# Two raw weight buffers instead of three, and a ninth split cell for the quarter products

## The chip, the cores and the metric

One core of a Trainium2 chip runs the whole kernel as one program. The metric is the device time of one execution in microseconds (us); all later numbers are in that unit unless they say ns.

## The reference

Two blocks of two layers each, over 512 tokens of width 1024, all in float32. The first block's layers mix tokens by retention, by a sparse attention over 128 chosen keys, and by dilated attention, and end in an MLP of width 4096. The second block has one layer with forgetting attention and pooling and one with a gated linear recurrence, each followed by a gated FFN of width 2816. The part that matters here is the MLP of the first block, which runs twice:

```
h = rms_norm(x, mlp_norm_w)
return x + jnp.square(jax.nn.relu(h @ w_up)) @ w_down
```

with `w_up` 1024 x 4096 and `w_down` 4096 x 1024 in each of the two layers.

## The kernel before

**Weights.** Every product of float32 operands is made of three TensorE passes over float32r parts: high by high, high by low, low by high. So each weight tile goes through four steps. SyncE loads a slot (up to 512 rows by 512 columns, 1 MB) into one of three raw buffers (`load_slots`, lines 326 and 323). ScalarE writes the high part (`rows_hi` line 337, `stream_hi` line 353, `units_hi` line 377). GpSimd writes raw less high, the low part (`stream_lo`, line 414 for rows and line 409 for units). TensorE multiplies (`group_tiles` line 452, `passes` line 485). The slots have one order for the whole program, and each engine goes through them in that order, each with its own other work between, in an order written out by hand. Semaphores count how far each has come: `loaded0` to `loaded2` one for each raw buffer, `hi_split`, `lo_split`.

**The ring.** The raw buffer of slot s is number s modulo `RING`. `load_slots` starts the load of slot s once the low parts of slot s - `RING` are all written:

```
if s >= RING:
    sp.wait_ge(sems["lo_split"], st.slots[s - RING].split)
```

**The MLP.** The hidden width is cut into eight pieces of 512. Piece 0 is a plain product. Pieces j = 1 to 7 (`CH1` - 1 of them) go by `quarter_tiles`, a fast scheme with seven products instead of eight for a 2 x 2 blocking, for each of two slots. A unit is one of the seven: 512 x 128 weights, 12 matmuls of 128x256. Four of the seven units of a slot (`SUMS` = 1, 2, 3, 5) are sums or differences of weight quarters that VectorE makes first (`units_sum`, line 395), each in the place where its low part will stand; the second sum reads the first, the fourth the second. So `stream_lo` overwrites unit 1 only when two sums are done, unit 2 when four are, unit 3 when three are, unit 5 when four are. The parts of a unit lie in a cell; there are eight cells (`u_cells`), taken in turn, and a cell is free for a new unit when TensorE has used the old one.

In the stream the slots of a round j are: `ua` and `ua + 1` (the quarter slots of piece j), `ua + 2` and `ua + 3` (`w_down` of piece j - 1), then `ua + 4` and `ua + 5`, the quarter slots of the next piece. TensorE runs the 14 units of piece j and then the down products of piece j - 1. Between them it needs partial sums back from the others. In each slot, ahead of its fifth unit (n == 4) it waits for a copy of the first product, which ScalarE makes, and ahead of the sixth and seventh for additions that VectorE makes (`middle`, lines 1942 to 1946, which starts from that copy):

```
if n == 4:
    pe.wait_ge(*at("p1_copied", n_u + i + 1))
```

`p1_copy(j, i)` (line 1686) is the copy for slot i of round j. ScalarE's order of a round j >= 2 stands in lines 1723 to 1739: units 1 to 6 of `ua + 1` with the first copy between, four rows of `ua + 2`, the second copy, four rows of `ua + 3`, then the squares of the hidden values (`squared`) and the units of the next piece. VectorE's order stands in lines 2000 to 2016.

**The other stages.** The products of the mixers and of the gated FFN take their slots through `stream_hi` and up to six pairs of split buffers, in bursts.

Of the kernel before, what the change touches and what calls it, by code (L numbers as in the profile page):

```python
# [8 lines left out]
F32R = mybir.dt.float32r  # L9
# [3 lines left out]
P = 128  # L13
# [18 lines left out]
C_DSAQ, C_CKV, C_QIDX, C_KIDX, C_WIDX = 1024, 1280, 1408, 1920, 1984  # L32
C_DIL = 1992
KT = 4
RING, WPAIR = 3, 2
BANKS = 8
HALF = 4
REGION = 61568


UNITS = 7
# [69 lines left out]
def build(nc, a, out):  # L111
    ctx = ExitStack()
    with ctx:
        top, end = [640], [229368]
        t_off = {}

        def place(name, shape, dt=F32, where=None):
            size = int(np.prod(shape[1:])) * 4
            off = where
            if where is None:  # L120
                off = top[0]
                top[0] += -(-size // 32) * 32
                assert top[0] <= end[0], (name, top[0])
            t = nc.alloc_sbuf_tensor_at(name, shape, dt, offset=off)
            t_off[name] = off
            return t

        def two(t):
            return t[:].rearrange("p (b t) -> p b t", b=2)

        h_hi, h_lo = place("h_hi", [P, DB, S], F32R), place("h_lo", [P, DB, S], F32R)
        hid_hi, hid_lo = place("hid_hi", [P, DB, S], F32R), place("hid_lo", [P, DB, S], F32R)
        w_hi = [place(f"w_hi{i}", [P, KT, 512], F32R) for i in range(WPAIR)]
        w_lo = [place(f"w_lo{i}", [P, KT, 512], F32R) for i in range(WPAIR)]
        tab = place("tab", [P, T_SHARED])
        sq_both = place("sq_both", [P, 2, S])
        tmp_both = place("tmp_both", [P, 2, S])
        region, region_end = top[0], top[0] + REGION
        top[0] = region_end
# [14 lines left out]
        pT_more = place("pT_more", [P, S])  # L154
        stat = place("stat", [P, 4 * P])
# [5 lines left out]
        acc_at = region + 32768 + 4192  # L161
# [17 lines left out]
        def more_cell(name, i, off_hi, off_lo):  # L179
            cell_hi[name, i] = place(f"c_hi_{name}{i}", [P, 512], F32R, where=off_hi)[:]  # L180
            cell_lo[name, i] = place(f"c_lo_{name}{i}", [P, 512], F32R, where=off_lo)[:]
            cell_f[name, i] = place(f"c_f_{name}{i}", [P, 512], where=off_lo)[:]

        for i in range(7):
            more_cell("more", i, region_end - 4096 * (i + 1), region_end - 4096 * i - 2048)
        more_cell("more", 7, t_off["pT_more"], t_off["stat"])
        for i in range(8):
            more_cell("t", i, region + 2048 * i, region + 16384 + 2048 * i)
        assert region + 32768 <= region_end - 7 * 4096 and acc_at + 16384 <= region_end
        u_cells = [("more", i) for i in range(8)]  # L190
        u_q = [two(t) for t in (tmp[0][:], tmp[1][:], sq[0][:], sq[1][:])]
        u0_q = [tmp[1], sq[0], sq[1]]
        u_p1, u_p16 = two(p_more), two(rs2)
# [9 lines left out]
        ps = ctx.enter_context(nc.psum_tensor("ps", [P, BANKS, 512], F32))  # L203

        names = (
            "loaded0 loaded1 loaded2 hi_split lo_split slot_used bank_ready bank_free consts vecs x_in0 x_in1 x_in2 x_in3 table late wf_in eps_set "
            "sq_ready sq_used xq_ready xq_used ssq_done ln_done rstd_ready rs_mid both_ready h_hi_done h_lo_done dve_link act_link pool_link pad_zero "
            "relu_ready hid_sq hid_hi_done hid_lo_done v_ready q_high q_low kk_high kk_low k_high k_low kv_high dq_high dq_low sel_done lfr_zero f_high f_low idx_relu idx_ready idx_used kv_up kv_out ckv_in ckv_n "
            "rot_in ret_swap decay_in ret_sin ret_cos ret_rotd ret_s ret_p ret_o head_w col_T col_ready "
# [119 lines left out]
        def rows_hi(act, s, k0, k1):  # L329

            slot, r = st.slots[s], s % RING
            if k0 == 0:
                act.wait_ge(sems[f"loaded{r}"], slot.landed)
            for k in range(k0, k1):
                if slot.free[k] is not None:
                    act.wait_ge(sems[slot.free[k][0]], slot.free[k][1])
                act.activation(slot.hi(k)[:, 0:slot.width], raw[r][:, k, 0:slot.width], ACT.Copy).then_inc(
                    sems["hi_split"], 1)
            st.hi_at = s + 1
# [17 lines left out]
        def quarter(s, i, j):  # L357

            return raw_u[s % RING][:, 4 * j:4 * j + 4, P * i:P * i + P]

        def unit(t):
            return t.rearrange("p (k c) -> p k c", k=4)

        def units_hi(act, s, i0, i1):

            slot = st.slots[s]
            if i0 == 0:
                act.wait_ge(sems[f"loaded{s % RING}"], slot.landed)
            for i in range(i0, i1):
                if slot.free[i] is not None:  # L370
                    act.wait_ge(sems[slot.free[i][0]], slot.free[i][1])
                if i in SUMS:
                    act.wait_ge(sems["sum_done"], slot.sum0 + SUMS.index(i) + 1)
                    of = unit(cell_f[slot.cells[i]])
                else:
                    of = quarter(s, *SINGLE[i])
                act.activation(unit(slot.hi(i)), of, ACT.Copy).then_inc(sems["hi_split"], 1)  # L377
            st.hi_at = s + 1

        def units_sum(dve, s, n0, n1):  # L380

            slot = st.slots[s]
            if n0 == 0:
                dve.wait_ge(sems[f"loaded{s % RING}"], slot.landed)
            s1, s2, s3, s4 = (unit(cell_f[slot.cells[i]]) for i in SUMS)
            w11, w12, w21, w22 = (quarter(s, i, j) for i in range(2) for j in range(2))
            for n in range(n0, n1):
                i = SUMS[n]
                if slot.free[i] is not None:
                    dve.wait_ge(sems[slot.free[i][0]], slot.free[i][1])  # L390
                if n in (1, 3):
                    dve.wait_ge(sems["sum_done"], slot.sum0 + (n + 1) // 2)
                o, p, q, op = ((s1, w21, w22, ALU.add), (s2, s1, w11, ALU.subtract), (s3, w11, w21, ALU.subtract),
                               (s4, w12, s2, ALU.subtract))[n]
                sg["sum_done"].by(dve.tensor_tensor(o, p, q, op))  # L395
# [770 lines left out]
        CH1, CH2 = D_FF // 512, D_FF2 // 512  # L1166
# [218 lines left out]
        def first_layer(block, L):  # L1385
# [12 lines left out]
            def u_slot(j):  # L1398
                return st.groups[pl.up[j]].first
# [185 lines left out]
            def _(act):  # L1585
# [98 lines left out]
                def p1_copy(j, i):  # L1684
                    act.wait_ge(sems["unit_used"], st.slots[u_slot(j) + i].unit0 + 1)
                    sg["p1_copied"].by(act.activation(u_p1[:, i, :],
                                                      ps[:, HALF * st.groups[pl.up[j]].half, 256 * i:256 * i + 256], ACT.Copy))
# [17 lines left out]
                ua = u_slot(1)  # L1705
# [17 lines left out]
                for j in range(1, CH1):  # L1723
                    ua = u_slot(j)
                    if j >= 2:
                        units_hi(act, ua + 1, 1, 2)
                        p1_copy(j, 0)
                        units_hi(act, ua + 1, 2, 7)
                    rows_hi(act, ua + 2, 0, 4)
                    if j >= 2:  # L1730
                        p1_copy(j, 1)
                    rows_hi(act, ua + 3, 0, 4)
                    for n in range(4):
                        squared(j, n)
                    if j < CH1 - 1:
                        units_hi(act, ua + 4, 0, 7)
                        units_hi(act, ua + 5, 0, 1)
                    else:
                        stream_hi(act, nxt.s0 + 2)
                for k in range(DB):  # L1740
# [3 lines left out]
            def _(dve):  # L1744
# [118 lines left out]
                def add_out(g, m, b):  # L1863
                    dve.wait_ge(sems["bank_ready"], HALF * g + m + 1)
                    sg["bank_free"].by(dve.tensor_tensor(x[:, b, :], x[:, b, :], ps[:, HALF * st.groups[g].half + m, :],  # L1865
                                                         ALU.add))
# [107 lines left out]
                ua = u_slot(1)  # L1974
# [25 lines left out]
                for j in range(1, CH1):  # L2000
                    ua = u_slot(j)
                    if j >= 2:
                        for m in range(4):
                            add_out(pl.down[j - 2][1], m, 4 + m)
                        units_sum(dve, ua + 1, 0, 2)
                        units_sum(dve, ua + 1, 2, 3)
                        middle(j, 0)
                        units_sum(dve, ua + 1, 3, 4)
                        middle(j, 1)
                    ends(j)  # L2010
                    if j < CH1 - 1:
                        units_sum(dve, ua + 4, 0, 4)
                    for n in range(4):
                        quad_low(j, n)
                    for m in range(4):
                        add_out(pl.down[j - 1][0], m, m)
                for m in range(4):
                    add_out(pl.down[CH1 - 2][1], m, 4 + m)
                for b in range(DB):
# [611 lines left out]
```

## Time and profile before

| | us |
|---|---|
| median of 3 runs | 2395.11 |
| the runs | 2391.58, 2395.11, 2395.20 |
| the profiled execution | 2391.58 |
| its span, first to last instruction | 2389.8 |
| TensorE busy (matmul) | 2341.5 |
| GpSimd busy | 1229.2 |
| VectorE busy | 1347.5 |
| ScalarE busy | 1047.3 |

The page of the profile names the engines PE (TensorE matmul), PEld (TensorE weight load), DVE (VectorE), ACT (ScalarE), POOL (GpSimd) and SP (SyncE). A row of the timeline has the start, the time until the end of the last instruction in it, engine, line, operation, output and inputs, and how many instructions it merges; in brackets stands how long the engine was idle before it, and what released it.

### The profile page before, as it was taken

What the parts mean: (1) busy time and instruction counts of PE and PEld (TensorE: products, weight loads), DVE (VectorE), ACT (ScalarE), POOL (GpSimd) and SP (SyncE); (2) the same over time, 40 slices, a digit from 0 to 9 for tenths busy, and PEclk for the clock granted to TensorE, in tenths of its full rate; (3) what the DMA queues carried; (4) which work ended last, traced back from release to release, by engine and by line L of the source; (5) the groups of instructions that cost most, each with busy time, mean ns of one, the idle gap of its engine ahead of it and who ended that gap; (6) DMA issues with size and microseconds to landing.
All of it is one profiled execution on the core that took longest, in us unless ns stands there. A gap on an engine that the chain in (4) does not pass through costs nothing.

```text
span 2389.8 us, 32547 instructions
## 1 busy us (share of the span) xinstructions
PE 2341.5 (98%) x12840; PEld 1929.5 (81%) x12840; DVE 1347.5 (56%) x2210; ACT 1047.3 (44%) x1654; POOL 1229.2 (51%) x915
## 2 busy tenths in 40 slices
PE   8999999999999999999999999999999999999997
PEld 6777688989877767898988769888889779888887
DVE  4687587675548866867665446322225768322224
ACT  5345573444343456553444455322224485322223
POOL 4435277786543253787783453554454334554442
PEclk9999999999999999999999999999999999999999
DMA  5213123232322131233232212322332312322331
GB/s 187 75 62 107 36 88 106 91 105 89 106 89 71 56 113 54 88 107 106 89 123 88 85 36 62 115 88 88 106 106 89 106 53 80 115 89 88 105 106 36
DMA packets 153975, 214.58 MB, mean 90 GB/s; under 512 B 7776, under 2 KB 94944, under 8 KB 153568
## 3 DMA queue, kind: packets, MB, share of 16 engines
q1 hardware_dynamic: 153824, 212.51, 27.3%
q8 instruction: 102, 1.67, 0.3%
q14 instruction: 49, 0.40, 0.1%
HBM read 208.30 MB, written 2.10 MB: 88 GB/s over the span
## 4 chain that ended last, share of the span: by engine, by line
PE 86%; DVE 5%; ACT 4%; POOL 3%; issue 2%; SPq 0%; DMA 0%; ACTq 0%; DVEq 0%; POOLq 0%
PE ps L452 64%; PE ps L485 13%; POOL w_lo L414 2%; PE ps L1024 2%; PE ps L1005 2%; PE ps L1047 1%; PE ps L2185 1%; PE ps L1499 1%; DVE h_lo L748 1%; DVE x L871 1%; DVE tmp_both L866 1%; PE ps L1537 1%; ACT w_hi L353 0%; PE ps L1546 0%; ACT L672 0%
## 5 line engine op out<-in xcount | busy, mean ns | idle before, releaser
L414 POOL TENSOR_TENSOR w_lo<-raw,w_hi 128x512 fp32r<-128x512 f32 (+1 forms) x648 | 859.6, 1365 | 982.4 <-ACT w_hi L353 977.1
L452 PE MATMUL ps<-h_hi,w_hi 128*128 128x512 f32 (+1 forms) x1248 | 507.4, 407 | 10.5 <-POOL w_lo L414 10.4
L452 PE MATMUL ps<-h_hi,w_lo 128*128 128x512 f32 (+1 forms) x1248 | 487.4, 391 | 0.0
L452 PE MATMUL ps<-h_lo,w_hi 128*128 128x512 f32 (+1 forms) x1248 | 487.2, 390 | 0.0
L452 PE MATMUL ps<-hid_hi,w_hi 128*128 128x512 f32 x928 | 366.9, 395 | 10.3 <-POOL w_lo L414 4.8
L452 PE MATMUL ps<-hid_hi,w_lo 128*128 128x512 f32 x928 | 361.5, 390 | 0.0
L452 PE MATMUL ps<-hid_lo,w_hi 128*128 128x512 f32 x928 | 361.4, 389 | 0.0
L353 ACT ACTIVATE w_hi<-raw 128x2048 fp32r<-128x2048 f32 (+2 forms) x145 | 246.3, 1724 | 172.9 <-PE ps L452 110.8
L452 PEld LDWEIGHTS ps<-h_hi,w_hi 128*128 128x128 f32 (+1 forms) x1248 | 234.5, 188 | 72.4 <-issue 18.0
L452 PEld LDWEIGHTS ps<-h_hi,w_lo 128*128 128x128 f32 (+1 forms) x1248 | 233.8, 187 | 51.5 <-issue 0.2
L452 PEld LDWEIGHTS ps<-h_lo,w_hi 128*128 128x128 f32 (+1 forms) x1248 | 234.3, 188 | 50.7 <-issue 5.5
L409 POOL TENSOR_TENSOR c_lo_more<-c_f_more,c_hi_more 128x512 fp32r<-128x512 f32 x112 | 171.7, 1548 | 120.7 <-DVE c_f_more L395 112.6
L452 PEld LDWEIGHTS ps<-hid_hi,w_hi 128*128 128x128 f32 x928 | 174.4, 188 | 52.9 <-POOL w_lo L414 8.3
L452 PEld LDWEIGHTS ps<-hid_hi,w_lo 128*128 128x128 f32 x928 | 174.2, 188 | 36.7
L452 PEld LDWEIGHTS ps<-hid_lo,w_hi 128*128 128x128 f32 x928 | 174.3, 188 | 35.1 <-issue 1.0
L377 ACT ACTIVATE c_hi_more<-c_f_more 128x512 fp32r<-128x512 f32 x112 | 70.5, 631 | 240.5 <-DVE c_f_more L395 238.9
L969 DVE TENSOR_TENSOR tmp_both<-ps,rstd 128x512 f32<-128x512 f32 x48 | 33.0, 690 | 248.2 <-PE ps L452 248.1
L2330 ACT ACTIVATE tmp_both<-tmp_both 128x512 f32<-128x512 f32 x44 | 27.6, 631 | 267.7 <-DVE tmp_both L969 266.4
L1865 DVE TENSOR_TENSOR x<-x,ps 128x512 f32<-128x512 f32 x160 | 102.3, 679 | 75.3 <-PE ps L452 75.3
L1130 ACT ACTIVATE p<-p,stat 128x128 f32<-128x128 f32 (+3 forms) x128 | 71.8, 561 | 136.8 <-DVE stat L1092 136.6
L485 PE MATMUL ps<-t_hi,c_lo_more 128*128 128x256 f32 x448 | 126.5, 282 | 0.0
L485 PE MATMUL ps<-t_lo,c_hi_more 128*128 128x256 f32 x448 | 126.3, 282 | 0.0
(355 smaller groups left out, 4524.6 us busy)
## 6 DMA issues: line engine op xcount, KB each, us to landing
raw<-in_w_down SPq DMA_DIRECT2D x32, 1024.0 KB, 4.9
raw_u<-in_w_up SPq DMA_DIRECT2D x28, 1024.0 KB, 5.2
raw<-in_ffn_w_gate SPq DMA_DIRECT2D x44, 512.0 KB, 3.8
raw<-in_ffn_w_up SPq DMA_DIRECT2D x44, 512.0 KB, 4.7
raw<-in_w_in SPq DMA_DIRECT2D x20, 1024.0 KB, 5.0
raw<-in_ffn_w_down SPq DMA_DIRECT2D x20, 1024.0 KB, 4.9
raw<-in_w_out SPq DMA_DIRECT2D x8, 1024.0 KB, 6.4
raw<-in_ev_w_in SPq DMA_DIRECT2D x8, 1024.0 KB, 5.1
```

Of the source, the lines that this page charges most:

```text
L353: act.activation(w_hi[slot.buf][:, k:k + n, 0:slot.width], raw[r][:, k:k + n, 0:slot.width], ACT.Copy).then_inc(sems["hi_split"], n)
L377: act.activation(unit(slot.hi(i)), of, ACT.Copy).then_inc(sems["hi_split"], 1)
L409: pool.tensor_tensor(unit(slot.lo(k)), of, unit(slot.hi(k)).bitcast(F32), ALU.subtract).then_inc(sems["lo_split"], 1)
L414: pool.tensor_tensor(slot.lo(k)[:, 0:slot.width], raw[r][:, k, 0:slot.width], slot.hi(k)[:, 0:slot.width].bitcast(F32), ALU.subtract).then ...
L452: mm = pe.matmul(o, lh, rh, start=first and q == 0, stop=last and q == 2, skip_group_check=True)
L485: mm = pe.matmul(o, lh, rh, start=first and q == 0, stop=last and q == 2, skip_group_check=True)
L969: sg["bank_free"].by(dve.tensor_tensor(o, src, rstd[:, 0:width], ALU.mult))
L1005: mm = pe.matmul(ps[:, e, 0:n], a_q[rows, j, q], a_k[rows, kb, 0:n], start=c == 0, stop=last)
L1024: mm = pe.transpose(ps[:, 2, kb * P:(kb + 1) * P], p_t[i % self.PB][:, kb * P:(kb + 1) * P], ident)
L1130: sg["p_ready"].by(act.activation(p_t[i % self.PB][:, 0:w], p_t[i % self.PB][:, 0:w], ACT.Exp, bias=sn[:, i:i + 1], scale=SCALE, accum_out ...
L1865: sg["bank_free"].by(dve.tensor_tensor(x[:, b, :], x[:, b, :], ps[:, HALF * st.groups[g].half + m, :], ALU.add))
L2330: sg["relu_ready"].by(act.activation(tmp[m][:], tmp[m][:], ACT.Silu))
```

## The change

`RING` goes from 3 to 2, so there are two raw buffers and a load waits for the slot two before it. The pairs of split buffers that were counted by `WPAIR` are counted by `RING`, which leaves them two. The 8 KB for each partition that this frees go to a ninth cell of 4 KB (`u_cells` from 8 to 9), to a larger scratch area for DMA descriptors (512 to 1024 bytes, so every tensor starts 512 bytes later), and the rest to the region's size (`REGION`).

In the rounds of the MLP the order moves by one unit and three rows. ScalarE splits the second unit of `ua + 1` already at the end of the round before; the second copy of a round, `p1_copy(j, 1)`, which stood between the rows of `ua + 2` and those of `ua + 3`, now stands behind three of the four rows of `ua + 3`. VectorE makes the first sum of `ua + 1` at the end of the round before.

```diff
-RING, WPAIR = 3, 2
+RING = 2
...
-REGION = 61568
+REGION = 69248
...
-        top, end = [640], [229368]
+        top, end = [1152], [229368]
...
-        w_hi = [place(f"w_hi{i}", [P, KT, 512], F32R) for i in range(WPAIR)]
-        w_lo = [place(f"w_lo{i}", [P, KT, 512], F32R) for i in range(WPAIR)]
+        w_hi = [place(f"w_hi{i}", [P, KT, 512], F32R) for i in range(RING)]
+        w_lo = [place(f"w_lo{i}", [P, KT, 512], F32R) for i in range(RING)]
...
-        for i in range(7):
+        for i in range(8):
             more_cell("more", i, region_end - 4096 * (i + 1), region_end - 4096 * i - 2048)
-        more_cell("more", 7, t_off["pT_more"], t_off["stat"])
+        more_cell("more", 8, t_off["pT_more"], t_off["stat"])
...
-        u_cells = [("more", i) for i in range(8)]
+        u_cells = [("more", i) for i in range(9)]
...
                 for j in range(1, CH1):
                     ua = u_slot(j)
                     if j >= 2:
-                        units_hi(act, ua + 1, 1, 2)
+                        units_hi(act, ua + 1, 2, 3)
                         p1_copy(j, 0)
-                        units_hi(act, ua + 1, 2, 7)
+                        units_hi(act, ua + 1, 3, 7)
                     rows_hi(act, ua + 2, 0, 4)
+                    rows_hi(act, ua + 3, 0, 3)
                     if j >= 2:
                         p1_copy(j, 1)
-                    rows_hi(act, ua + 3, 0, 4)
+                    rows_hi(act, ua + 3, 3, 4)
                     for n in range(4):
                         squared(j, n)
                     if j < CH1 - 1:
                         units_hi(act, ua + 4, 0, 7)
-                        units_hi(act, ua + 5, 0, 1)
+                        units_hi(act, ua + 5, 0, 2)
...
-                        units_sum(dve, ua + 1, 0, 2)
-                        units_sum(dve, ua + 1, 2, 3)
+                        units_sum(dve, ua + 1, 1, 3)
                         middle(j, 0)
                         units_sum(dve, ua + 1, 3, 4)
                         middle(j, 1)
...
                     for m in range(4):
                         add_out(pl.down[j - 1][0], m, m)
+                    if j < CH1 - 1:
+                        units_sum(dve, ua + 5, 0, 1)
...
-    nc = bacc.Bacc("TRN2", target_bir_lowering=False, num_devices=1, dynamic_dma_scratch_size=512)
+    nc = bacc.Bacc("TRN2", target_bir_lowering=False, num_devices=1, dynamic_dma_scratch_size=1024)
```

## Rows read from the trace of the kernel before

**Rows 1.** The page, part 1: busy time of each engine.

```profile
PE 2341.5 (98%) x12840; PEld 1929.5 (81%) x12840; DVE 1347.5 (56%) x2210; ACT 1047.3 (44%) x1654; POOL 1229.2 (51%) x915
```

**Rows 2.** Waits of TensorE: total us, times, longest.

```profile
PE ps L452 <- POOL w_lo L414: 15.3, 19, 7.8
```

**Rows 3.** Stretch of the first MLP: length, busy PE, PEld, DVE, ACT, POOL.

```profile
312.00:603.00 291.00, 288.39 (x1824) 261.36 (x1823) 211.93 (x228) 137.19 (x241) 227.44 (x152) 1.00 0.30 98
```

**Rows 4.** Timeline, TensorE, round j = 3: first matmuls of A0 and B4.

```profile
414.50 0.29 PE L485 MATMUL ps<-h_hi,c_hi_more 128*128 128x256 f32 x1
...
430.23 0.29 PE L485 MATMUL ps<-h_hi,c_hi_more 128*128 128x256 f32 x1
```

**Rows 5.** Timeline, ScalarE, the same round: rows of `ua + 2`, second copy.

```profile
423.85 2.18 ACT L337 ACTIVATE w_hi<-raw 128x512 fp32r<-128x512 f32 x4
426.16 0.38 ACT L1686 ACTIVATE p_more<-ps 128x256 f32<-128x256 f32 x1
```

**Rows 6.** Timeline, GpSimd, the same round: low parts of B1, B2 and B3, C.

```profile
418.43 1.29 POOL L409 TENSOR_TENSOR c_lo_more<-c_f_more,c_hi_more 128x512 fp32r<-128x512 f32 x1 [6.20 <-DVE c_f_more L395]
422.73 2.54 POOL L409 TENSOR_TENSOR c_lo_more<-c_f_more,c_hi_more 128x512 fp32r<-128x512 f32 x2 [3.01 <-DVE c_f_more L395]
...
428.98 5.47 POOL L414 TENSOR_TENSOR w_lo<-raw,w_hi 128x512 fp32r<-128x512 f32 x4
```

**Rows 7.** Timeline, VectorE, the same round: first sum, last addition of `middle`, fourth sum.

```profile
416.22 0.69 DVE L395 TENSOR_TENSOR c_f_more<-raw_u 128x512 f32<-128x512 f32 x1 [0.83 <-PE ps L485]
...
421.09 0.42 DVE L1946 TENSOR_TENSOR tmp_both<-tmp_both,ps 128x256 f32<-128x256 f32 x1
421.89 0.69 DVE L395 TENSOR_TENSOR c_f_more<-raw_u,c_f_more 128x512 f32<-128x512 f32 x1 [0.39 <-PE ps L485]
```

**Rows 8.** Timeline, SyncE, the same round.

```profile
411.00 0.37 SPq L326 DMA_DIRECT2D raw<-in_w_down  x1
429.05 5.80 SPq L323 DMA_DIRECT2D raw_u<-in_w_up  x2
```

**Rows 9.** The page, part 6: issues, KB each, median us to landing.

```profile
raw<-in_w_down SPq DMA_DIRECT2D x32, 1024.0 KB, 4.9
```

**Rows 10.** Timeline of TensorE; stretches (granted clock third from the end).

```profile
1410.31 1.83 PE L2167 MATMUL ps<-u,pw 128*128 128x512 f32 x2 [2.58 <-POOL u L2115]
...
2378.17 1.03 PE L654 MATMUL ps<-sq_both,tab 128*128 128x256 f32 x4
...
1410.60:1414.00 3.40, 3.40 (x14) 1.65 (x13) 1.50 (x5) 0.89 (x2) 3.40 (x3) 0.50 0.00 0
...
2383.00:2386.00 3.00, 0.00 (x0) 0.00 (x0) 2.79 (x6) 0.00 (x0) 0.00 (x0) 0.57 0.48 169
```

**Rows 11.** Timeline, ScalarE, gated FFN.

```profile
1634.50 1.92 ACT L353 ACTIVATE w_hi<-raw 128x2048 fp32r<-128x2048 f32 x1 [6.60 <-DMA raw<-in_ffn_w_up]
```

**Rows 12.** Timeline, GpSimd, the same burst.

```profile
1624.38 20.06 POOL L414 TENSOR_TENSOR w_lo<-raw,w_hi 128x512 fp32r<-128x512 f32 x16 [11.71 <-ACT w_hi L353]
```

**Rows 13.** Timeline, TensorE: it comes to the third slot of that burst.

```profile
1652.25 0.39 PE L452 MATMUL ps<-h_hi,w_hi 128*128 128x512 f32 x1
```

**Rows 14.** Timeline, ScalarE, end of the first gated FFN.

```profile
1823.63 0.63 ACT L636 ACTIVATE ssum<-acc 128x512 f32<-128x512 f32 x1 [5.99 <-DVE acc L855]
```

**Rows 15.** Second gated layer: SyncE, landing of `wx`, first matmul with `wa`.

```profile
1875.57 0.37 SPq L326 DMA_DIRECT2D raw<-in_od_w_in  x1
...
wx<-in_od_w_x SPq DMA_DIRECT2D x1, 1024.0 KB, 10.1
...
1887.83 0.59 PE L2185 MATMUL ps<-xr,wa 128*128 128x512 f32 x1
```

**Rows 16.** Timeline, VectorE in round 1 and TensorE's first unit of round 2.

```profile
353.30 1.78 DVE L395 TENSOR_TENSOR c_f_more<-raw_u 128x512 f32<-128x512 f32 x1
...
366.92 4.26 DVE L1865 TENSOR_TENSOR x<-x,ps 128x512 f32<-128x512 f32 x7
...
372.74 0.29 PE L485 MATMUL ps<-h_hi,c_hi_more 128*128 128x256 f32 x1
```

More of the change, by code:

```diff
@@ L182, in more_cell @@
             cell_f[name, i] = place(f"c_f_{name}{i}", [P, 512], where=off_lo)[:]
-        for i in range(7):
+        for i in range(8):
             more_cell("more", i, region_end - 4096 * (i + 1), region_end - 4096 * i - 2048)
-        more_cell("more", 7, t_off["pT_more"], t_off["stat"])
+        more_cell("more", 8, t_off["pT_more"], t_off["stat"])
         for i in range(8):
             more_cell("t", i, region + 2048 * i, region + 16384 + 2048 * i)
-        assert region + 32768 <= region_end - 7 * 4096 and acc_at + 16384 <= region_end
-        u_cells = [("more", i) for i in range(8)]
+        assert region + 32768 <= region_end - 8 * 4096 and acc_at + 16384 <= region_end
+        u_cells = [("more", i) for i in range(9)]
         u_q = [two(t) for t in (tmp[0][:], tmp[1][:], sq[0][:], sq[1][:])]
@@ L205, in build @@
         names = (
-            "loaded0 loaded1 loaded2 hi_split lo_split slot_used bank_ready bank_free consts vecs x_in0 x_in1 x_in2 x_in3 table late wf_in eps_set "
+            "loaded0 loaded1 hi_split lo_split slot_used bank_ready bank_free consts vecs x_in0 x_in1 x_in2 x_in3 table late wf_in eps_set "
             "sq_ready sq_used xq_ready xq_used ssq_done ln_done rstd_ready rs_mid both_ready h_hi_done h_lo_done dve_link act_link pool_link pad_zero "
```

## The prediction

> **What bounds the kernel now.** The busy line of the page comes first: TensorE works for 2341.5 of 2389.8 us, so at most 48.3 us can be won and every new TensorE wait is paid in full [rows 1]. The waits of TensorE say where it does wait: 15.3 us in 19 waits on GpSimd's low parts of `group_tiles` (7.8 of it at the start); no row of that view names line 485, `passes`, which runs the quarter tiles that the change reorders [rows 2]. The MLP stage of the first layer by stretch says the same: 288.4 of 291 us busy [rows 3]. So this stage has next to nothing to give. What can be lost is seen by walking through one of its rounds, j = 3 of the first layer (410 to 456 us), engine by engine. Call its four slots A, B (the quarter slots `ua`, `ua+1`) and C, D (the rows of `w_down`, `ua+2`, `ua+3`), and their units A0 to A6, B0 to B6.
>
> TensorE begins A0 at 414.50 and B4, eleven units on, at 430.23 [rows 4]: 1.43 us a unit, so the down rows follow at 434.5. B4 (n == 4 in `quarter_tiles`) needs the second `p1_copy`, which ScalarE gives at 426.16, 0.38 us long, so 3.7 us early [rows 5]. Ahead of it ScalarE splits the four rows of C (2.18 us from 423.85), right behind it those of D. GpSimd takes B1 at 418.43, B2 to B6 in one run from 422.73, then C at 428.98 [rows 6]. VectorE makes the first of B's four sums at 416.22 and the fourth at 421.89 [rows 7]. SyncE issues D's load at 411.00, right as GpSimd ends A, and the next one at 429.05, as it ends B [rows 8]: with three raw buffers a load waits for the slot three before it. A 1 MB load of `w_down` lands 4.9 us after its issue [rows 9].
>
> **The ring of two.** Now the load of a slot waits for the low parts of the slot two before: D's for B's, not A's. B's low parts end only after TensorE is well into B. First, when do they end with nine cells instead of eight? A cell is reused nine units later, so B1 finds a free cell ahead of time, B2's is freed by A0, B5's by A3. GpSimd, however, may overwrite B1's sum only when the second sum exists, and B2's only when the fourth does (`stream_lo`, counts 2, 4, 3, 4). The second sum now comes where the first stood, 416.2; B1's low part follows at about 417.0. The fourth sum waits for A3 (414.50 + 4 x 1.43 = 420.2) and for the three additions of `middle(j, 0)`, the last of which waits for A3 too: 420.4 + 0.45, so the sum runs at 420.9 to 421.6 instead of 421.89 to 422.58. B2 to B6 then take their 6.3 us (428.98 less 422.73), to 427.9. The ninth cell wins 1.1 us on GpSimd, no more.
>
> D's load is issued at 427.9 and lands 4.9 us later, 432.8; ScalarE sees it at about 432.9. And here the third edit decides: `p1_copy(j, 1)` now stands behind `rows_hi(ua + 3, 0, 3)`, thus behind the wait for this load. Three rows at 0.53 us apart (four take 2.18 [rows 5]) bring it to 434.5, its end to 434.9; TensorE starts B4 at 435.0, not 430.2. That is a stall of 4.8 us. Behind it nothing is late again: the additions of `middle(j, 1)` (0.42 us each [rows 7]) fit beside B4, C is split and subtracted meanwhile, D's low parts end at about 438.5, long before TensorE needs D at 450. The next round starts 4.8 us late as a whole, with the same distances, so it does not heal. It holds for j = 2 to 7, as round 1 has its copies in other places: 6 in each of 2 layers, 12 x 4.8 = 57.6 us.
>
> The Trainium skill ("DMA: Bandwidth & Descriptors", Bandwidth, Measured) gives an estimate of 6.15 us for a transfer of 1 MB from HBM; the row of this trace says 4.9, and is for transfers issued from SyncE. With the page's figure each stall would be 6.0 us, and the forecast 15 us later.
>
> **The clock.** Gaps of this length also put TensorE's clock in question. In this trace it stood at 0.50 of full speed (1.2 instead of 2.4 GHz) from 1410.6 to 1414.0, behind a gap of 2.58 us that followed thin work; after the last matmuls, which end at 2379.2, its mean was 0.57 over 2383 to 2386, so it fell at about 2383.4, 4.2 us on [rows 10]. Both are shorter than a stall of 4.8 us. Bounds: nothing, or 3.4 us x 0.5 = 1.7 us at each stall. I take 1.2: it falls in nearly every stall, but part of the slow time lies in the gap itself. 12 x 1.2 = 14.4 us.
>
> **The ring in the other stages.** In the gated FFN four slots make one burst: ScalarE splits three of them and then waits 6.60 us for the fourth's load [rows 11], and GpSimd works through 16 rows without a pause, 1.25 us each [rows 12]. With two buffers the third slot's load waits for the end of the first (1624.38 + 4 x 1.25 = 1629.4), lands at 1634.6, and its low parts run from 1636.6 instead of 1634.4: 2.2 us late, the fourth slot's likewise. TensorE comes to the third slot's tiles at 1652.25 [rows 13], 12.8 us after its old end at 1639.5. So the cost is nothing; without this cover it would be 2.2 us a burst, about ten bursts over both layers. At the end of that FFN the same delays move ScalarE's fourth split of the boundary to 1820.7 to 1822.6; its next work comes at 1823.63 [rows 14], covered by 1.0 us. On SyncE the loads of `wa` and `wx` stand behind a load that now waits until 1875.5: they start 8.4 us later, and with 10.1 us to landing the second is there at 1886.6, before the first matmul that waits for both, 1887.83 [rows 15]; cover 1.2 us. If either cover fails, it costs 1 to 3 us once.
>
> One small term stays: round 2 starts from a load that now waits for C of round 1 (352.8), so VectorE's sums start at 358.0, not 353.30, and the bank additions behind them reach 372.1 instead of 366.92, with the bank of A0 free at 372.8, just after TensorE wants it (372.74) [rows 16]. I charge 0.5 us twice, 1 us.
>
> **Moved sums, a larger scratch.** One sum of B moves from the front of a round to the end of the one before, 0.69 to 1.78 us on VectorE [rows 7, 16], where VectorE waits for the last bank anyhow: nothing. The larger scratch only shifts addresses; the transfers are SyncE's, as in [rows 9]. Nothing.
>
> **Sum.** 57.6 + 14.4 + 1 = 73 us on the profiled execution's 2391.6 (span 2389.8 and 1.8 around it): 2464.6. The runs' median, 2395.1, lies 3.5 above this execution, so I say 2466.
>
> **Rivals.**
> (a) The stall without any clock loss: 2391.6 + 57.6 = 2449. For it speaks the full clock to 2383.4; against it the fall behind only 2.58 us. I count it to the same case, chance 0.25 within it.
> (b) Not slower: the ninth cell pulls the whole of B forward. If GpSimd were not held by the sums, B1 to B6 could run at 1.25 us behind the cells; B6's cell is freed by A4 at 421.7, and B could end at 423. D would land at 428.0, the copy end at 430.1, and B4 start in time. The stall is gone from the point where B's low parts end before 423.1. Then 2392 to 2395. Against it stand the counts 2 and 4, which already cost GpSimd 6.20 us and 3.01 us in this round [rows 6]. Chance 0.05. From there to a gain needs a TensorE wait to vanish, and the whole stage has 2.6 us of them [rows 3], 5.2 in both layers: 2387, chance 0.03.
> (c) The ring also bares TensorE in the FFN: ten bursts at 2.2 to 5 us, 22 to 50 us more, 2488 to 2515. Against it the cover of 10 us and more. Chance 0.07.
> (d) D lands sooner or the order heals within a few rounds, so that only the first stall of each layer counts: 2391.6 + 2 x 6 + 1 = 2405. Chance 0.05.
> The forecast with (a) keeps 0.80.
>
> **Range.** Low end: 4.0 us a stall with the clock full, 2391.6 + 48 = 2440. High end: 6.5 us a stall on the runs' upper base, 2395 + 78 = 2473, and 1.1 us more in each if the ninth cell wins nothing, 2487; with the small covers, 2490. A measurement here tells 0.2%, about 5 us, from no change. Faster 0.03, within it 0.05, slower 0.92.
>
> **What would show it.** Right: at line 485 in the waits of TensorE 12 waits near 4.8 us released by ScalarE's copy at 1686; that copy behind three rows of line 337; ScalarE waiting for `raw<-in_w_down`, which no row of before lists; D's load issued as B's last low part ends; the FFN's busy share unchanged; some half-speed stretches behind the stalls. Wrong, if B's low parts end 4.8 us earlier against A0 than before, if the load lands in under 1 us, or if waits on GpSimd appear in the FFN.

## The result, and the profile after

The changed kernel takes 2474.88 us (median of 4 runs, 2473.72 to 2476.83); the kernel before, beside it on the same chip, 2394.26 (4 runs, 2391.58 to 2395.2). The ratio is 1.0339 (95% interval 1.0322 to 1.0357): slower by 81 us; 2466 had been predicted. The profiled execution took 2473.49 us, its span is 2471.7, 81.9 longer than that of before.

The page's line of busy times, in the form of [rows 1]:

```profile
PE 2367.4 (96%) x12840; PEld 1953.7 (79%) x12840; DVE 1291.4 (52%) x2210; ACT 1044.0 (42%) x1654; POOL 1204.7 (49%) x915
```

The counts of instructions are those of before, and still TensorE is busy for 25.9 us more. So part of the loss is matmuls that take longer; 81.9 - 25.9 = 56.0 us is time in which it stands. The waits of TensorE name that part; the two longest totals (total us, times, longest) are:

```profile
PE ps L485 <- POOL w_lo L414: 55.9, 12, 5.0
PE ps L452 <- POOL w_lo L414: 14.9, 18, 7.8
```

The second is [rows 2] again. The first is new: 12 waits, 55.9 us, at the line that runs the quarter tiles, none elsewhere. The releaser named is GpSimd's low parts; the prediction had named ScalarE's copy, and experiments 1 and 3 decide between them.

Now round j = 3 of the first layer, engine by engine. TensorE starts A0 and then B4 (idle time before it in brackets), the counterpart of [rows 4]:

```profile
421.63 0.29 PE L485 MATMUL ps<-h_hi,c_hi_more 128*128 128x256 f32 x1
...
442.44 0.55 PE L485 MATMUL ps<-h_hi,c_hi_more 128*128 128x256 f32 x1 [4.85 <-POOL w_lo L414]
```

B4 comes 20.8 us after A0 instead of 15.7, and its first matmul takes 0.55 us, not 0.29. GpSimd's low parts of B1, of B2 and B3, and then of C (compare [rows 6]):

```profile
424.12 1.30 POOL L409 TENSOR_TENSOR c_lo_more<-c_f_more,c_hi_more 128x512 fp32r<-128x512 f32 x1 [7.79 <-DVE c_f_more L395]
428.83 2.55 POOL L409 TENSOR_TENSOR c_lo_more<-c_f_more,c_hi_more 128x512 fp32r<-128x512 f32 x2 [3.42 <-DVE c_f_more L395]
...
435.08 4.96 POOL L414 TENSOR_TENSOR w_lo<-raw,w_hi 128x512 fp32r<-128x512 f32 x4
```

B's low parts end at 435.08, 13.45 us after A0; before it was 428.98 - 414.50 = 14.48. That is the ninth cell's 1.0 us. SyncE then, where D's load was issued 3.5 us ahead of A0 in [rows 8]:

```profile
435.15 0.37 SPq L326 DMA_DIRECT2D raw<-in_w_down  x1
440.08 6.82 SPq L323 DMA_DIRECT2D raw_u<-in_w_up  x2
```

It is issued 13.5 us after A0, as B ends; the second row is the next load, which starts as C's low parts end. ScalarE, against [rows 5]:

```profile
440.36 1.67 ACT L337 ACTIVATE w_hi<-raw 128x512 fp32r<-128x512 f32 x3 [8.33 <-DMA raw<-in_w_down]
441.93 0.36 ACT L1686 ACTIVATE p_more<-ps 128x256 f32<-128x256 f32 x1
442.19 0.62 ACT L337 ACTIVATE w_hi<-raw 128x512 fp32r<-128x512 f32 x1
```

It waits 8.33 us for the load, splits three rows, makes the copy, which ends at 442.29, and TensorE starts 0.15 us later. The stretches behind this stall and behind that of round 2 show the rest (length; busy PE, PEld, DVE, ACT, POOL; the granted clock is third from the end, full speed is 1.00):

```profile
437.60:442.40 4.80, 0.00 (x0) 0.00 (x0) 0.07 (x1) 2.04 (x5) 3.79 (x5) 0.98 0.64 213
442.40:445.60 3.20, 3.16 (x15) 3.19 (x16) 3.08 (x5) 0.62 (x2) 3.20 (x3) 0.50 0.72 253
391.00:393.60 2.60, 0.00 (x0) 0.01 (x1) 0.10 (x1) 2.07 (x5) 1.88 (x3) 0.50 0.25 59
393.70:397.80 4.10, 4.10 (x19) 4.10 (x20) 3.42 (x5) 1.50 (x4) 3.97 (x3) 0.50 0.61 215
312.00:641.00 329.00, 298.60 (x1812) 270.60 (x1811) 186.90 (x225) 134.48 (x239) 221.60 (x155) 0.95 0.28 90
```

After all 12 stalls the matmuls run at 0.50. In five of them the low stretch lasts 3.4 us, in seven 6.8 us, and in all but one it began within the gap, as in the third row. Counting only what lies behind the restart, in stretches of 0.4 us, 2.8 to 6.2 us of each round run at half speed, 51 us in all. The last row is the first MLP [rows 3]: nearly the same work (1812 matmuls recorded against 1824) in 38 us more, TensorE 10.2 us longer busy with it, the granted clock 0.95 on average.

The other stages are as before. The gated FFN, stretch of the same work in both kernels, first before, then after:

```profile
1497.00:1815.50 318.50, 317.72 (x1399) 261.88 (x1398) 85.26 (x127) 88.96 (x84) 155.94 (x125) 1.00 0.31 101
```

```profile
1578.90:1897.40 318.50, 317.73 (x1399) 261.91 (x1398) 85.25 (x127) 89.49 (x84) 154.06 (x123) 1.00 0.31 99
```

### The profile page after: what moved, and what is told of

Its sections match the earlier page's. It is cut to its first block and busy times, and to the rows that moved or that the text cites. A ratio compares the mean times of both kernels' runs of the same rounds, so it can differ in the third digit from the quotient of the medians.

```text
span 2471.7 us, 32545 instructions
## 1 busy us (share of the span) xinstructions
PE 2367.4 (96%) x12840; PEld 1953.7 (79%) x12840; DVE 1291.4 (52%) x2210; ACT 1044.0 (42%) x1654; POOL 1204.7 (49%) x915
## 5 line engine op out<-in xcount | busy, mean ns | idle before, releaser
L414 POOL TENSOR_TENSOR w_lo<-raw,w_hi 128x512 fp32r<-128x512 f32 (+1 forms) x648 | 834.1, 1323 | 1002.7 <-ACT w_hi L353 987.7
L452 PE MATMUL ps<-h_hi,w_hi 128*128 128x512 f32 (+1 forms) x1248 | 507.4, 407 | 10.2 <-POOL w_lo L414 10.1
L452 PE MATMUL ps<-hid_hi,w_hi 128*128 128x512 f32 x928 | 366.9, 395 | 10.2 <-POOL w_lo L414 4.7
L485 PE MATMUL ps<-h_hi,c_hi_more 128*128 128x256 f32 x336 | 106.5, 317 | 55.9 <-POOL w_lo L414 55.9
L409 POOL TENSOR_TENSOR c_lo_more<-raw_u,c_hi_more 128x512 fp32r<-128x512 f32 x84 | 130.2, 1557 | 60.1 <-ACT c_hi_more L377 60.1
```

The source lines that it names most:

```text
L409: pool.tensor_tensor(unit(slot.lo(k)), of, unit(slot.hi(k)).bitcast(F32), ALU.subtract).then_inc(sems["lo_split"], 1)
L414: pool.tensor_tensor(slot.lo(k)[:, 0:slot.width], raw[r][:, k, 0:slot.width], slot.hi(k)[:, 0:slot.width].bitcast(F32), ALU.subtract).then ...
L452: mm = pe.matmul(o, lh, rh, start=first and q == 0, stop=last and q == 2, skip_group_check=True)
L485: mm = pe.matmul(o, lh, rh, start=first and q == 0, stop=last and q == 2, skip_group_check=True)
```

## Experiments

Each experiment ran on the same chip as runs of the kernel before, which took 2393.66 us beside experiments 1 to 4 and 2393.99 us beside 5 to 7.

**1. The changed kernel with the copy put back.** Ring of two, nine cells and the moved sum stay; `p1_copy(j, 1)` stands again between C's rows and D's.

```
-                    rows_hi(act, ua + 3, 0, 3)
                     if j >= 2:
                         p1_copy(j, 1)
-                    rows_hi(act, ua + 3, 3, 4)
+                    rows_hi(act, ua + 3, 0, 4)
```

> The changed kernel with one line moved back: the second copy of a round stands again between the rows of ua + 2 and those of ua + 3. Ring of two, nine cells and the moved sums stay. Theory 1 (the copy is queued behind the wait for the load of ua + 3): the 12 gaps of TensorE near 4.7 us at line 485 and all half-speed stretches behind them go, 2391 to 2398 us. ScalarE still waits some 8 us in each round for raw<-in_w_down, now behind the copy. Theory 2 (what the trace names as the releaser, GpSimd's low parts of the rows, is what TensorE lacks, because loads come late with two buffers): near 2475 us, as the loads are as late as before.

Measured: 2394.61 us, ratio 1.0005 (0.9996 to 1.0014). Everything is gone, the clock loss too (mean granted clock 0.997, in the changed kernel 0.985). ScalarE in round 3, where A0 starts at 415.91:

```profile
427.63 0.39 ACT L1686 ACTIVATE p_more<-ps 128x256 f32<-128x256 f32 x1 [1.33 <-PE ps L485]
434.34 2.19 ACT L337 ACTIVATE w_hi<-raw 128x512 fp32r<-128x512 f32 x4 [6.33 <-DMA raw<-in_w_down]
```

D's load is no earlier: SyncE issues it at 429.43, 13.5 us after A0, as in the changed kernel, and ScalarE waits 6.33 us for it (some 8 were expected). GpSimd's low parts of D follow from 435.06. Yet B4 starts at 431.71, 15.8 us after A0 and ahead of all of these. So neither the load nor D's low parts hold TensorE; what stands behind the load on ScalarE does.

**2. The order alone.** The kernel before, three buffers and eight cells, with the copy behind three rows of D.

```
+                    rows_hi(act, ua + 3, 0, 3)
                     if j >= 2:
                         p1_copy(j, 1)
-                    rows_hi(act, ua + 3, 0, 4)
+                    rows_hi(act, ua + 3, 3, 4)
```

> The kernel before, with three raw buffers and eight cells, and only the copy put behind three of the four rows of ua + 3. Theory 1: the load of ua + 3 has landed long before (it is issued 15 us ahead), so the copy comes 1.6 us later than before, ends near A0 + 13.6 and B4 needs it at A0 + 15.7: 2391 to 2398 us, no gap at line 485. Rival (the order alone does the harm, by ScalarE's time for three rows): gaps in each round, above 2400 us.

Measured: 2393.96, ratio 1.0002 (0.9993 to 1.0011), no wait at line 485. ScalarE in round 3, where A0 starts at 414.05:

```profile
423.40 3.74 ACT L337 ACTIVATE w_hi<-raw 128x512 fp32r<-128x512 f32 x7
427.04 0.36 ACT L1686 ACTIVATE p_more<-ps 128x256 f32<-128x256 f32 x1
```

With D's load issued ahead of A0 the seven rows of C and D are split without a wait, and the copy starts 13.0 us after A0 instead of 11.7 [rows 4, 5]. B4 comes at 15.7, so it still has time to spare.

**3. One row ahead of the copy instead of three.** The changed kernel, two rows moved back behind the copy.

```
-                    rows_hi(act, ua + 3, 0, 3)
+                    rows_hi(act, ua + 3, 0, 1)
                     if j >= 2:
                         p1_copy(j, 1)
-                    rows_hi(act, ua + 3, 3, 4)
+                    rows_hi(act, ua + 3, 1, 4)
```

> The changed kernel with the copy behind one row of ua + 3 instead of three. Theory 1: it still waits for the load, but 2 x 0.53 = 1.06 us less of ScalarE's work stands ahead of it: gaps of about 3.6 us instead of 4.66, 12.7 us less in all, 2462 us if the clock falls as often and as long as now; down to 2450 us if the shorter gap lets it fall less. Theory 2: no change, 2475 us.

Measured: 2460.11 (2452.98 to 2461.98), ratio 1.0272 (1.0257 to 1.0288). The wait of TensorE, and ScalarE in round 3:

```profile
PE ps L485 <- ACT p_more L1686: 43.2, 12, 3.9
```

```profile
438.87 0.63 ACT L337 ACTIVATE w_hi<-raw 128x512 fp32r<-128x512 f32 x1 [8.09 <-DMA raw<-in_w_down]
439.40 0.36 ACT L1686 ACTIVATE p_more<-ps 128x256 f32<-128x256 f32 x1
```

The gaps shrink by 55.9 - 43.2 = 12.7 us for two rows fewer: 12 x 2 x 0.53. They follow the place of the copy, and now the profile names it. B4 and GpSimd's low parts of D in round 3:

```profile
439.91 0.36 PE L485 MATMUL ps<-h_hi,c_hi_more 128*128 128x256 f32 x1 [3.57 <-ACT p_more L1686]
439.57 2.53 POOL L414 TENSOR_TENSOR w_lo<-raw,w_hi 128x512 fp32r<-128x512 f32 x2 [0.77 <-ACT w_hi L337]
```

The first of D's low parts ends at about 440.8 (half of the 2.53 us for two), 0.9 us after B4 has started, so TensorE did not wait for it. In the changed kernel GpSimd's first low part of D ended at about the same time as the copy (441.06 + 1.25 = 442.3), and the profile gave the wait to that one. The execution profiled here, 2452.98 us, is the fastest of the four, with a mean granted clock of 0.991; the others had 0.984 to 0.987 and took 2458.5 to 2462.0. The median is thus 12.7 us of gaps and some 2 us of clock below the changed kernel.

**4. TensorE kept busy in the gap.** The changed kernel, and ahead of the wait of B4 in each of the 12 rounds 36 matmuls of 128x256 into a bank that is overwritten later; nobody reads what they write.

```
+                        if i == 1 and n_u >= 2:
+                            for q in range(36):
+                                pe.matmul(ps[:, HALF * (1 - gr.half), 0:256], unit(slot.hi(3))[:, q % 4, :],
+                                          h_hi[:, q % 4, t0], start=True, stop=True, skip_group_check=True)
                         pe.wait_ge(*at("p1_copied", n_u + i + 1))
```

> The changed kernel with 36 further matmuls of 128x256 ahead of each wait for the second copy, rounds 2 to 7; they write a bank that the next products overwrite, and their results are not used. At 0.12 us each they fill 4.3 of the gap of about 4.7 us. Theory 1 with the clock as its second term: the work resumes at the same moment as now (it waits for the copy), but at full speed, so the slow matmuls behind the gap go, which are 23.7 us of the 81.9: 2449 to 2453 us, granted clock near 0.998. Rival (the matmuls behind a gap are slow for another reason, such as what the other engines then read and write): 2475 us and slow matmuls as before.

Measured: 2452.26 (2450.5 to 2454.51), ratio 1.0248 (1.0233 to 1.0264). The wait at line 485, and the stretch over the stall of round 3:

```profile
PE ps L485 <- ACT p_more L1690: 3.3, 11, 0.8
```

```profile
436.00:443.00 7.00, 6.85 (x57) 6.64 (x56) 2.76 (x4) 2.46 (x5) 6.37 (x6) 1.00 0.70 247
```

The clock stays at 1.00 throughout the MLPs, and the time falls by 2474.9 - 2452.3 = 22.6 us (by the two ratios 21.8, with some 5 us either way). That is the price of the clock alone, 1.9 us a stall. What is left, 2452.3 - 2393.7 = 58.6 us, is the stall, 12 x 4.9. That can be a little too much: in one of the 12 rounds no wait is left behind the 36 matmuls, which may there have lasted longer than the gap. The copy (line 1690 in this kernel) is again the one named as releaser.

**5. Ring of two and the order, with eight cells.** The kernel before with this line and the edit of experiment 2.

```
-RING, WPAIR = 3, 2
+RING, WPAIR = 2, 2
```

> Two raw buffers and the copy behind three rows of ua + 3, but eight cells and the sums where they were before. Theory 1: without the ninth cell GpSimd ends the second quarter slot 1.1 us later, the load of ua + 3 starts and lands 1.1 us later, and each of the 12 gaps grows from 4.66 to about 5.8 us: 13 us more than the changed kernel, 2488 us, up to 6 us more if the clock stays low longer. Rival (the ninth cell moves nothing on GpSimd): 2475 us.

Measured: 2490.17, ratio 1.0397 (1.0381 to 1.0412), 15 us slower than the changed kernel. The waits of TensorE:

```profile
PE ps L485 <- POOL w_lo L414: 68.0, 12, 5.8
```

The gaps grow by 68.0 - 55.9 = 12.1 us, 1.0 a round on average: just the time by which the ninth cell lets B's low parts end earlier. In round 3 they end 14.5 us after A0 here. The remaining 2 to 3 us are within what the intervals leave open. In the profiled executions TensorE's busy time grows too, by 2371.9 - 2367.4 = 4.5 us, so that slower matmuls are the likely rest.

**6. Ring of two alone.** The kernel before with that one line changed.

> The kernel before with two raw buffers instead of three and nothing else. Theory 1: each later load is hidden, also in the bursts of the gated FFN, as the copy does not stand behind it: 2391 to 2398 us, and TensorE's waits as before. Theory 3 (two buffers cost in themselves): above 2400 us, with more waits on GpSimd's low parts at line 452.

Measured: 2393.72, ratio 0.9999 (0.999 to 1.0008). No wait at line 485; the waits of ScalarE, and its timeline in round 3:

```profile
ACT w_hi L337 <- DMA raw<-in_w_down: 91.3, 14, 7.6
```

```profile
426.10 0.38 ACT L1686 ACTIVATE p_more<-ps 128x256 f32<-128x256 f32 x1
433.89 2.20 ACT L337 ACTIVATE w_hi<-raw 128x512 fp32r<-128x512 f32 x4 [7.41 <-DMA raw<-in_w_down]
```

ScalarE waits nearly as long for its loads as in the changed kernel (91.3 us against 99.5), and it costs nothing: the copy has been made ahead of the wait. Experiments 2 and 6 are nothing each, experiment 5 has both and loses 96 us. The loss belongs to neither edit but to the pair.

**7. Earlier rows in round 1.** If little is to be won at the ring, is anything to be won elsewhere? At the foot of round 1 GpSimd works through eight rows from 346.92, and TensorE waits for it three times. Here, on the kernel before, ScalarE splits three rows of `ua + 2` ahead of the last `hidden(3)` of round 1.

```
                     hidden(2)
+                    rows_hi(act, u_slot(1) + 2, 0, 3)
                     hidden(3)
...
-                    rows_hi(act, ua + 2, 0, 4)
+                    rows_hi(act, ua + 2, 3 if j == 1 else 0, 4)
```

> A try at a faster kernel, from the kernel before: in round 1 ScalarE splits three rows of ua + 2 ahead of the last hidden block (it idles there for 1.6 us) instead of behind it. GpSimd, done with the units at 344.3, need not wait until 346.9; the 1.9 us of TensorE's waits on the rows in each layer and part of the 0.9 us ahead of them go: 4 to 5 us less than before, 2389 us. If the last hidden block is late by the rows instead, no change or 1 us more.

Measured: 2389.27 (11 runs, 2386.97 to 2390.2), ratio 0.9979 (0.9971 to 0.9988): the fastest of all kernels here, 4.7 us below the kernel before. That is 0.2%, small but outside the interval. TensorE at that place, first before, then with the edit:

```profile
348.30 0.47 PE L452 MATMUL ps<-hid_hi,w_hi 128*128 128x512 f32 x1 [0.88 <-issue]
349.94 0.50 PE L452 MATMUL ps<-hid_hi,w_hi 128*128 128x512 f32 x1 [0.71 <-POOL w_lo L414]
351.19 0.50 PE L452 MATMUL ps<-hid_hi,w_hi 128*128 128x512 f32 x1 [0.28 <-POOL w_lo L414]
352.88 0.50 PE L452 MATMUL ps<-hid_hi,w_hi 128*128 128x512 f32 x1 [0.73 <-POOL w_lo L414]
```

```profile
348.69 0.50 PE L452 MATMUL ps<-hid_hi,w_hi 128*128 128x512 f32 x1 [0.50 <-DVE hid_lo L1919]
351.53 0.50 PE L452 MATMUL ps<-hid_hi,w_hi 128*128 128x512 f32 x1 [0.51 <-POOL w_lo L414]
```

2.60 us of waits become 1.01. If the second layer gains the same, that is 3.2 us. The two profiled spans differ by 2.3 us, the medians by 4.7; what makes up that difference is not shown.

## Why the prediction held, and where it did not

**The stall (57.6 us predicted).** Measured 55.9 us as gaps and 58.6 as time (experiment 4). In round 3 each link of the chain lay within 0.3 us of where the prediction had put it, counted from A0: second sum of B at 1.7, B1's low part at 2.5, the run from B2 at 7.2 (predicted 7.1), the end of B's low parts and D's load at 13.4 and 13.5 (predicted 13.4), the start of B4 at 20.8 (predicted 20.5), as ScalarE got D 5.2 us after its issue, not 5.0. VectorE's rows carry the two sums:

```profile
423.28 0.69 DVE L395 TENSOR_TENSOR c_f_more<-c_f_more,raw_u 128x512 f32<-128x512 f32 x1 [0.76 <-PE ps L485]
428.01 0.68 DVE L395 TENSOR_TENSOR c_f_more<-raw_u,c_f_more 128x512 f32<-128x512 f32 x1
```

That they are the cause is shown by experiments 1, 3 and 5: without the copy behind the load, no loss; with the copy 1.06 us sooner, the gaps 1.07 shorter on average; with B's end 1.0 later, 1.0 longer. It does not heal: there are 12 waits of 4.5 to 5.1 us, which rules out rival (d).

The Trainium skill ("TensorE: Matmul & The Clock Gate", Architectural detail) states that the queues of ScalarE and VectorE are strictly first in, first out. The traces agree, with 8.33 us in which ScalarE holds a copy of 0.36 us behind a wait for a load.

**The load.** Issue to landing was 5.0 us (4.9 in [rows 9]):

```profile
raw<-in_w_down SPq DMA_DIRECT2D x32, 1024.0 KB, 5.0
```

The 6.15 us of the Trainium skill ("DMA: Bandwidth & Descriptors", Bandwidth, Measured), a figure for transfers issued from GpSimd, would have given, as an estimate, stalls of 6.0 us. The measured gaps, 55.9 / 12 = 4.7 us, decide for the trace's row.

**The clock (14.4 us predicted): the step that was mis-sized.** It costs 22.6 us with some 5 us either way, so 1.5 to 2.3 a stall; the middle, 1.9, is above even the upper bound of 1.7. I had taken one low stretch of 3.4 us, as in [rows 10], for the longest there is, and that was wrong: seven of twelve lasted 6.8 us. The other half, that a part of it lies in the gap, was about right: 1.2 of 1.7 leaves 0.29 of the stretch to the gap, and measured it was 64.6 - 51 = 14 of 64.6 us, 0.21. Half of the 51 us at 1.2 GHz behind the restarts is 25.5; the measured price is a little below that. It was this term, 8 us too small, that made most of the difference between 2466 and 2475. Rival (a), no clock loss, is refuted by the same rows.

The Trainium skill ("TensorE: Matmul & The Clock Gate", HAM oscillation) reckons the penalty as the throttled time times (1 - 1.2/2.4). The throttled time by the trace is 5 x 3.4 + 7 x 6.8 = 64.6 us, so that the estimate by this rule would be 32 us; experiment 4 measured 22.6, and the measurement decides. Of the difference, 14 / 2 = 7 us is time in which TensorE stood anyhow.

**Round 2's sums (1 us predicted): nothing.** The mechanism is there: VectorE waits for the load and begins at 358.43 (predicted 358.0, before 353.30 [rows 16]).

```profile
358.43 0.80 DVE L395 TENSOR_TENSOR c_f_more<-raw_u 128x512 f32<-128x512 f32 x1 [4.66 <-DMA raw_u<-in_w_up]
...
368.93 2.47 DVE L1866 TENSOR_TENSOR x<-x,ps 128x512 f32<-128x512 f32 x4
```

But the work behind it took less time than before, this sum 0.80 us and not 1.78, and the additions came at 368.93, not at the predicted 372.1. I had carried the old durations over to a time when they no longer held. The sum was off as well: 366.92 + (358.0 - 353.30) is 371.6, not 372.1, and with 0.7 for the addition of that bank A0's bank would have been free at 372.3, ahead of 372.74. By its own rows the term should have been nothing. A0 of round 2 began at 373.13, 0.39 later than before, and that shift had been there already at 348.7, ahead of these sums.

**The FFN (nothing predicted).** As predicted in size and cover. GpSimd's burst and ScalarE's split of the fourth slot:

```profile
1706.22 10.06 POOL L414 TENSOR_TENSOR w_lo<-raw,w_hi 128x512 fp32r<-128x512 f32 x8 [11.72 <-ACT w_hi L353]
1718.51 5.05 POOL L414 TENSOR_TENSOR w_lo<-raw,w_hi 128x512 fp32r<-128x512 f32 x4 [2.23 <-ACT w_hi L353]
```

```profile
1722.52 1.92 ACT L353 ACTIVATE w_hi<-raw 128x2048 fp32r<-128x2048 f32 x1 [4.08 <-DMA raw<-in_ffn_w_up]
```

The 16 rows without a pause [rows 12] are broken by the 2.2 us that the prediction worked out, and by 0.95 us more ahead of the fourth slot, where it had said none, and TensorE's busy time in the stage is unchanged (317.73 against 317.72 us of 318.50). This refutes rival (c), and so does experiment 6, where two buffers cost nothing in the whole kernel.

**The boundaries (nothing predicted).** Covered, with nothing to spare in one of two:

```profile
1902.55 1.92 ACT L353 ACTIVATE w_hi<-raw 128x2048 fp32r<-128x2048 f32 x1 [5.33 <-DMA raw<-in_od_w_in]
1905.47 0.63 ACT L636 ACTIVATE ssum<-acc 128x512 f32<-128x512 f32 x1 [1.01 <-DVE acc L855]
```

ScalarE waits 1.01 us for the sum behind its late split, which is the cover predicted. The load of `wx`, on the other hand, lands after 11.2 us instead of the 10.1 of [rows 15]: issued at 1958.37, there at 1969.57, and the first matmul that needs it starts at 1969.66. It cost nothing, but 0.1 us is no cover; a slightly slower transfer would have been a wait.

**The ninth cell** won 1.0 us in B's low parts (1.1 predicted), and no more; the counts of the sums held GpSimd, against rival (b). By experiments 1 and 6 it is worth nothing once the copy is in its place.

**What would show it.** I had said that the waits would name ScalarE's copy. They named GpSimd's low parts, and to take that name at its word would have pointed to a wrong repair, more speed for GpSimd: in experiment 1 the low parts of D come after B4, and nothing is lost.

## To carry to other kernels

ScalarE takes its instructions in the order written, as the 8.33 us above show, so a short instruction that another engine needs soon must not stand behind one that waits for a transfer; whether it matters depends on how far ahead that transfer is issued, and so on the number of buffers. Each of the two edits can measure as nothing and the pair as 4%, so test such edits together and one by one. When a forecast has TensorE standing for some microseconds, add the clock as a term of its own, here 1.9 us (1.5 to 2.3) to each gap of 4.7, and check a named releaser against its neighbours before you act on it.

## What the runs showed that I had not expected

- The granted clock stayed low for 6.8 us behind seven of the twelve stalls and for 3.4 behind five, with gaps all between 4.5 and 5.1 us. Between gaps so close their length does not tell which. From run to run it goes with it: in the profiled execution of experiment 3, with gaps of 3.4 to 3.9 us, the clock fell in nine of twelve rounds, each time for 3.4 us, and in that of experiment 5, with gaps of 5.6 to 5.8 us, it fell in all twelve, in eleven of them for 6.8 us. What decides in a single gap is open; no experiment here varied it by itself.
- The releaser that the profile names is an inference from events close in time: the same wait stood against GpSimd at 55.9 us and, with the copy 1 us sooner, against ScalarE at 43.2.
- The same sum of VectorE took 1.78 us in the kernel before [rows 16] and 0.80 at the same place of the changed kernel, where it ran 5 us later. What made it shorter was not tested, so a duration read at one moment is an estimate for another.
